# Conditioning in two channel halves, with weight chunks between the conditioning chunks

## The edit

The first conditioning pairs are taken in another order (`ada_block`), so that the first two pairs hold shift and scale of channels 0 to 511 and the next two those of channels 512 to 1023. The tokens' scaling, and the first two projection chunks (`win_early`), are done in these two halves, the first as soon as two pairs are in. The loads follow: the first weight chunk comes behind four conditioning chunks, the second behind six, and later weight and conditioning chunks alternate. The other 28 chunks are spread over the projections `w` = 2 to 10 in another way, and their pairs rotate over PSUM banks 5, 6 and 7 (`ADA_BANKS`); `ada_turned` is called at other places to match. GpSimd's loads of the norm's rows move behind its mask of the spatial weights, and the modulation of the second half of layer 0 moves from `w` = 5 to `w` = 8.

```diff
--- before.py
+++ after.py
@@ -95,11 +95,11 @@
     NALL = DEPTH * NADA
 
 
-    GROUPS = {(0, 3): 2, (1, 0): 2}
+    GROUPS = {}
     for w in range(2, NWIN - 1):
         tok = WIN_ORDER[w] // 2 in (1, 4)
-        if w < 5:
-            GROUPS.update({(w, 0): 2, (w, 2): 2} if tok else {(w, 0): 2, (w, 1): 2})
+        if w in (4, 6, 8, 9, 10):
+            GROUPS.update({(w, 0): 2, (w, 2 if tok else 1): 2})
         else:
             GROUPS.update({(w, 1): 2})
     LATE = 4
@@ -111,14 +111,11 @@
     assert n == NEARLY
 
 
-    order = [("ada", i) for i in range(8)] + [("w", 0), ("w", 1), ("ada", 8)]
-    order += [("w", 2), ("ada", 9), ("w", 3), ("ada", 10), ("ada", 11)]
-    a = ADA_A + 4
-    for w in range(NWIN - 2):
-        n = sum(c for (v, _), c in GROUPS.items() if v == w + 2)
-        order += [("ada", i) for i in range(a, a + n // 2)] + ([("w", w + 4)] if w + 4 < NWIN else [])
-        order += [("ada", i) for i in range(a + n // 2, a + n)]
-        a += n
+    order = [("ada", i) for i in range(4)] + [("w", 0), ("ada", 4), ("ada", 5), ("w", 1), ("ada", 6), ("ada", 7)]
+    order += [("w", 2), ("ada", 8), ("w", 3), ("ada", 9), ("ada", 10), ("w", 4), ("ada", 11), ("w", 5)]
+    for w in range(6, NWIN):
+        order += [("ada", 3 * w - 6 + j) for j in range(3)] + [("w", w)]
+    order += [("ada", i) for i in range(3 * NWIN - 6, NEARLY)]
 
     late = {split_index["gate", 0, 1]: NEARLY, split_index["win", 1, WIN_ORDER[2]]: NEARLY + LATE}
     for i in range(NWIN, NSPLIT):
...
@@ -411,9 +408,14 @@
         def tiled(ap):
             return ap.rearrange("(k p) n -> p k n", p=P)
 
+        def ada_block(p):
+
+            return (0, 2, 1, 3)[p] if p < ADA_A // 2 else p % (NADA // 2)
+
         def chunk_source(kind, l, c):
             if kind == "ada":
-                return tiled(w_ada[l])[:, c % 2 * KD // 2:(c % 2 + 1) * KD // 2, c // 2 * 2 * CW:(c // 2 + 1) * 2 * CW]
+                b = ada_block(l * (NADA // 2) + c // 2)
+                return tiled(w_ada[l])[:, c % 2 * KD // 2:(c % 2 + 1) * KD // 2, b * 2 * CW:(b + 1) * 2 * CW]
             if kind == "win":
                 return tiled(w_in[l])[:, :, c * CW:(c + 1) * CW]
             if kind == "wout":
...
@@ -638,13 +640,13 @@
                 return u_mm.sem, u_mm.at(c, 1)
             return d_mm.sem, d_mm.at(c, KD - 1)
 
-        FREE_7 = group_ada[5, 1][0] // 2
+        ADA_BANKS = (6, 7, 6, 7, 4, 5, 6, 5, 6, 7, 5, 6, 7, 6, 7, 6, 7, 6)
+        FREE_7 = ADA_BANKS.index(7, ADA_A // 2)
+        assert len(ADA_BANKS) == NEARLY // 2 and FREE_7 == group_ada[6, 0][0] // 2
 
         def ada_bank(p):
 
-            if p >= NEARLY // 2:
-                return (5, 6, 7)[p % 3]
-            return (6, 5 if ADA_A // 2 <= p < FREE_7 else 7)[p % 2]
+            return ADA_BANKS[p] if p < NEARLY // 2 else (5, 6, 7)[p % 3]
 
         ada_wide = wide[:, 2 * CW - P:2 * CW]
 
...
@@ -735,10 +737,39 @@
                                         wh[:, kk, cols], wl[:, kk, cols], kk == 0, kk == KD - 1)
                         if kk == KD - 1:
                             last.then_inc(proj.sem, 1)
-                    ada_group(l, 0, kk)
                     if l and kk in (5, 7):
                         ada_turn()
-                ada_group(l, 1, 0)
+                n_proj[0] += 4
+
+            def win_early():
+
+                def part(w, wh, wl, kk):
+                    for m in range(2):
+                        cols = slice(m * P, (m + 1) * P)
+                        last = split_mm(bank[1 + 2 * w + m][:, 0:T], act_hi[:, kk, :], act_lo[:, kk, :],
+                                        wh[:, kk, cols], wl[:, kk, cols], kk == 0, kk == KD - 1)
+                        if kk == KD - 1:
+                            last.then_inc(proj.sem, 1)
+
+                chunk0 = split_chunk(("win", 0, WIN_ORDER[0]))
+                for kk in range(KD // 2):
+                    if kk % 2 == 0:
+                        pe.wait_ge(h_lo.sem, h_lo.at(0, kk // 2))
+                    part(0, *chunk0, kk)
+                ada_turn()
+                ada(6)
+                chunk1 = split_chunk(("win", 0, WIN_ORDER[1]))
+                part(1, *chunk1, 0)
+                part(1, *chunk1, 1)
+                ada(7)
+                part(1, *chunk1, 2)
+                ada_turn()
+                part(1, *chunk1, 3)
+                for kk in range(KD // 2, KD):
+                    if kk % 2 == 0:
+                        pe.wait_ge(h_lo.sem, h_lo.at(0, kk // 2))
+                    part(0, *chunk0, kk)
+                    part(1, *chunk1, kk)
                 n_proj[0] += 4
 
             def win(l, w):
@@ -837,26 +868,26 @@
                 last = pe.transpose(bank[3][:, kk * NC:(kk + 1) * NC], crow[:, kk * P:(kk + 1) * P], ident[0:NC, 0:NC])
             last.then_inc(first_T.sem, 1)
             pe.wait_ge(first_read.sem, 1)
-            for i in range(ADA_A):
+            for i in range(4):
                 ada(i)
-                if 3 <= i < 6:
-                    turn_x(2 * (i - 3))
-                    turn_x(2 * (i - 3) + 1)
-                if i == 5:
-                    pe.wait_ge(rows_in.sem, 16 * NROWS)
-                    for l in range(DEPTH):
-                        last = pe.transpose(bank[4][:, l * NV:(l + 1) * NV], vrow[:, l, :], ident[0:NV, 0:NV])
-                    last.then_inc(first_T.sem, 1)
             ada_turn()
+            for n in range(2 * NT):
+                turn_x(n)
+            pe.wait_ge(rows_in.sem, 16 * NROWS)
+            for l in range(DEPTH):
+                last = pe.transpose(bank[4][:, l * NV:(l + 1) * NV], vrow[:, l, :], ident[0:NV, 0:NV])
+            last.then_inc(first_T.sem, 1)
+            ada(4)
+            ada(5)
 
             for l in range(DEPTH):
                 for w in range(NWIN):
                     if w == 0:
-                        win_first(l)
+                        win_early() if l == 0 else win_first(l)
                     elif w > 1:
                         win(l, w)
...
@@ -1332,12 +1363,12 @@
                 act.wait_ge(h2_T.sem, i + 1)
                 act.activation(tok_hi[:, t, 512 * half:512 * half + 512], bank[1 + i % 4][:, :], ACT.Copy).then_inc(h2_hi.sem, 1)
 
-            def modulated(l, i, out):
+            def modulated(l, i, out, quarters=range(4)):
 
                 sh, sc = 3 * KD * i, 3 * KD * i + KD
-                for a in range(4):
+                for a in quarters:
                     if (l, i) == (0, 0):
-                        act.wait_ge(mod_read.sem, mod_read.at(0, 0))
+                        act.wait_ge(mod_read.sem, mod_read.at(0, 0) - 1 + a // 2)
                     else:
                         act.wait_ge(xn_ready.sem, xn_ready.at(l if i else l - 1, 4 * (1 - i) + a))
                     if i and a == 0:
@@ -1354,8 +1385,6 @@
                         act.wait_ge(hp_ready.sem, hp_ready.at(l, 4 * i + a))
                         act.wait_ge(hs_ready.sem, hs_ready.at(l, 4 * i + a))
                         act.activation(act_hi[:, ks, :], out[:, ks, :], ACT.Copy).then_inc(h_hi.sem, 1)
-                        if (l, i, a) == (0, 0, 0):
-                            make_hi(1)
                     elif a in (1, 2):
                         ada_rows(NALL - LATE + 2 * a - 1)
 
@@ -1370,27 +1399,27 @@
 
             act.wait_ge(crow_in.sem, 16 * 2)
             act.activation(crow[:], crow[:], ACT.Silu).then_inc(crow_silu.sem, 1)
-            for i in range(6):
-                ada_rows(i)
+            ada_rows(1)
+            ada_rows(3)
+            make_hi(0)
+            modulated(0, 0, hmix, (0, 1))
+            ada_rows(5)
             act.wait_ge(vec_ready.sem, 1)
-
             act.activation(lt[:, 2:4, :], lt[:, 0:2, :], ACT.Exp).then_inc(lt_exp.sem, 1)
-            ada_rows(6)
+            make_hi(1)
             ada_rows(7)
-            make_hi(0)
+            modulated(0, 0, hmix, (2, 3))
             evs = [0]
             for l in range(DEPTH):
-                modulated(l, 0, hmix)
                 base = split_index[("win", l, WIN_ORDER[0])]
                 if l:
+                    modulated(l, 0, hmix)
                     make_hi(base + 2)
                     for i in range(NEARLY + LATE, NEARLY + 2 * LATE):
                         ada_rows(i)
                 for w in range(NWIN):
                     make_hi(min(base + w + 2, base + NWIN - 1))
                     what, half = WIN_ORDER[w] // 2, WIN_ORDER[w] % 2
-                    for i in [j for kk in range(KD) for j in group_ada.get((0, kk), [])] if (l, w) == (0, 0) else []:
-                        ada_rows(i)
                     for m in range(NT if what in (1, 4) else 2):
                         act.wait_ge(proj.sem, evs[0] + 1)
                         b = bank[1 + evs[0] % NEV if evs[0] % NEV < 4 else 1 + evs[0] % 2]
@@ -1406,9 +1435,6 @@
                             func = {0: ACT.Gelu, 2: ACT.Silu, 3: ACT.Sigmoid, 5: ACT.Silu}[what]
```

(95 more changed lines are left out.)

## What the kernel has to compute

```python
c_act = jax.nn.silu(c)
for l in range(DEPTH):                                  # DEPTH = 2
    mod = jnp.einsum('bd,de->be', c_act, w_ada[l]) + b_ada[l]
    sh1, sc1, gt1, sh2, sc2, gt2 = [m[:, None, :] for m in jnp.split(mod, 6, axis=-1)]
    h = x * (1.0 + sc1) + sh1
    y, s_new, vn = token_mixer(h, ...)                  # begins with proj = h @ w_in
    x = layer_norm(ALPHA * x + gt1 * y, ln1_w[l], ln1_b[l])
    h = x * (1.0 + sc2) + sh2
    f_out = moe_swiglu(h, ...) if l % 2 else swiglu(h, ...)
    x = layer_norm(ALPHA * x + gt2 * f_out, ln2_w[l], ln2_b[l])
```

## Where the time went without the edit

| | before |
|---|---|
| time, median of 3 runs (lowest to highest) | 1555.37 us (1552.8 to 1558.49) |
| profiled execution: its own time | 1557.03 us |
| profiled execution: span in the profile | 1555.3 us |
| TensorE matmul busy | 1482.9 us, 95% |
| TensorE weight load busy | 1288.6 us, 83% |
| VectorE busy | 1171.3 us, 75% |
| ScalarE busy | 904.9 us, 58% |
| HBM traffic over the span | 267 GB/s |

### Its profile

One profiled execution on the slowest core, in us unless ns is written; L12 is line 12 of the kernel. 1 busy time (PEld: TensorE's weight loads), 2 busy tenths in 40 slices (PEclk: granted clock), 3 DMA queues, 4 the chain that ended last, 5 costly groups with the idle time before them and its releaser, 6 DMA issues.

```text
span 1555.3 us, 24714 instructions
## 1 busy us (share of the span) xinstructions
PE 1482.9 (95%) x9774; PEld 1288.6 (83%) x9774; DVE 1171.3 (75%) x1272; ACT 904.9 (58%) x853; POOL 47.0 (3%) x84
## 2 busy tenths in 40 slices
PE   5899999999998999997999999999999999999995
PEld 4789987999997899875788888888878888888874
DVE  2444777656558666766988889888898888988988
ACT  2445455433333656535767677676776776767763
POOL 2000000000000100001000000000000000000000
PEclk9899989999999899998999999999999999999998
DMA  9997636544443832244999999999999999999994
GB/s 330 352 374 258 204 116 224 170 143 132 159 163 110 263 110 81 75 150 148 354 350 360 334 353 351 331 368 335 343 348 336 353 344 336 359 343 366 345 364 170
DMA packets 217751, 416.21 MB, mean 268 GB/s; under 512 B 7923, under 2 KB 79773, under 8 KB 217638
## 3 DMA queue, kind: packets, MB, share of 16 engines
q1 hardware_dynamic: 214086, 402.31, 74.5%
q0 software_dynamic: 3552, 12.33, 2.8%
HBM read 407.79 MB, written 6.82 MB: 267 GB/s over the span
## 4 chain that ended last, share of the span: by engine, by line
PE 54%; DVE 4%; issue 1%; DMA 1%; ACT 1%; DVEq 0%; ACTq 0%
PE bank L675 15%; PE bank L677 15%; PE bank L676 15%; PE bank L1111 1%; PE bank L1149 1%; PE bank L678 1%; DVE w_lo L1658 1%; PE bank L679 1%; PE bank L680 1%; DMA raw_ring<-in_e_gate_dram 1%; PE bank L776 1%; PE bank L1192 1%; PE bank L1193 1%; DMA raw_ring<-in_e_down_dram 1%; PE bank L1058 0%
## 5 line engine op out<-in xcount | busy, mean ns | idle before, releaser
L1658 DVE TENSOR_TENSOR w_lo<-raw_ring,w_hi 128x2048 fp32r<-128x2048 f32 x265 | 606.3, 2290 | 96.5 <-ACT w_hi L1369 95.7
L1369 ACT ACTIVATE w_hi<-raw_ring 128x2048 fp32r<-128x2048 f32 x266 | 510.6, 1919 | 238.2 <-PE bank L677 213.9
L675 PE MATMUL bank<-w_hi,xg_hi 128*128 128x512 f32 (+1 forms) x768 | 293.2, 382 | 2.2 <-DVE w_lo L1658 2.2
L677 PE MATMUL bank<-w_hi,xg_lo 128*128 128x512 f32 (+1 forms) x768 | 288.9, 376 | 0.0
L676 PE MATMUL bank<-w_lo,xg_hi 128*128 128x512 f32 (+1 forms) x768 | 288.8, 376 | 0.0
L678 PE MATMUL bank<-act_hi,w_hi 128*128 128x320 f32 x736 | 232.4, 316 | 10.3 <-DVE act_lo L1711 8.1
L679 PE MATMUL bank<-act_lo,w_hi 128*128 128x320 f32 x736 | 228.4, 310 | 0.0
L680 PE MATMUL bank<-act_hi,w_lo 128*128 128x320 f32 x736 | 228.3, 310 | 0.0
L1649 DVE TENSOR_TENSOR w_lo<-raw_ring,w_hi 128x2048 fp32r<-128x2048 f32 x65 | 148.6, 2286 | 84.8 <-ACT w_hi L1291 84.6
L677 PEld LDWEIGHTS bank<-w_hi,xg_lo 128*128 128x128 f32 x768 | 144.3, 188 | 29.3
L675 PEld LDWEIGHTS bank<-w_hi,xg_hi 128*128 128x128 f32 x768 | 144.4, 188 | 28.0 <-DVE w_lo L1658 1.7
(11 more groups left out here) (337 smaller groups left out, 1892.2 us busy)
## 6 DMA issues: line engine op xcount, KB each, us to landing
raw_ring<-in_e_gate_dram SPq DMA_DIRECT2D x90, 1024.0 KB, 5.2
raw_ring<-in_e_up_dram SPq DMA_DIRECT2D x90, 1024.0 KB, 5.7
raw_ring<-in_e_down_dram SPq DMA_DIRECT2D x88, 1024.0 KB, 5.2
raw_ring<-in_w_ada_dram SPq DMA_DIRECT2D x30, 1024.0 KB, 7.2
raw_ring<-in_w_in_dram SPq DMA_DIRECT2D x24, 1024.0 KB, 9.4
raw_ring<-in_w_ff_gate_dram SPq DMA_DIRECT2D x11, 1024.0 KB, 5.3
raw_ring<-in_w_ff_up_dram SPq DMA_DIRECT2D x11, 1024.0 KB, 5.3
raw_ring<-in_w_ff_down_dram SPq DMA_DIRECT2D x11, 1024.0 KB, 4.9
```

Source lines behind the costliest of these rows:

```text
L675: pe.matmul(out, xh, wh, start=start, stop=False)
L677: return pe.matmul(out, xl, wh, start=False, stop=stop)
L1369: act.activation(w_hi[:, (NSPLIT + i) % SPL, :], raw[:, s, :], ACT.Copy).then_inc(hi_ready.sem, 1)
L1658: dve.tensor_tensor(w_lo[:, r, :], raw[:, s, :], w_hi[:, r, :].bitcast(F32), ALU.subtract).then_inc(lo_ready.sem, 1)
```

## Timing with the edit

Change in run time: +0.84%.

| | before | after |
|---|---|---|
| time, median of 4 runs (lowest to highest) | 1555.61 us (1552.8 to 1558.49) | 1569.43 us (1564.75 to 1570.42) |
| ratio to before, 95% interval | | 1.0084 (1.0067 to 1.0102) |
| profiled execution: its own time, span | 1557.03, 1555.3 us | 1564.75, 1563.0 us |
| first matmul behind layer 0's projections starts at | 188.68 us | 199.72 us |

A forecast was written before the change was run, and what follows sets the result against it. Loads were taken to set the pace for the first 40 us, then TensorE through layer 0's projections; 7 us plus 3 us saved, less 1 us of new waits, gave 9 us less: 1546 us (1538 to 1553).

The forecast's parts named there:

- The stall of up to 3.1 us on the gathering should go with the third bank and the later pairs, 3 us saved: Stretch 80 to 100 us: TensorE's idle time at VectorE's gathering of a pair should go, saving 3 us.
- New waits in the two-part start and among the levels give back perhaps 1 us: In the two-part start and among the levels, new waits were to take back perhaps 1 us of the saving.
- the strongest rival that the prediction named: Late last conditioning chunks, pairs' sums queued behind VectorE's levels: TensorE waits 10 us more, 1557 us; same 0.14, slower 0.09.
- Half of the first 96 matmuls done early, 7 us saved, the second half at 45 to 47 us: First two projection chunks: 48 matmuls done before the second half starts at 45 to 47 us, about 7 us saved.
- From there TensorE is the busiest engine, so idle time saved reaches the end: From the first projection to the end of layer 0's projections: TensorE nearly always busiest, so idle time removed should reach the end.

## Looking back

### Why the prediction was wrong

The prediction was 1546 us (1538 to 1553), faster; the kernel took 1569.43 us, 0.84% slower.

**Main cause.** In the changed kernel the projections `w` = 8, 9 and 10 carry two conditioning pairs each, and there the pairs have two PSUM banks in turn. The first pair of `w` = 9 or 10 needs the bank of the first pair of the projection before. VectorE frees it with a copy of 0.2 us, but that copy is written behind VectorE's other work for the new projection, which itself comes behind VectorE's work for the projection before: 8.6 us of work from 149.85 to 158.46 us at the longest wait. So TensorE does one tile, 24 matmuls or about 3.5 us, and stands still: 6.7 us at `w` = 9 and 4.0 us at `w` = 10, and with two shorter waits of this kind (1.8 us at `w` = 5, 0.7 us at `w` = 8) 13.1 us in all, against 4.0 before. With nothing changed but the place of these copies, at the start of VectorE's work for the projection, the waits fell to 3.3 us, the projections ended 11.9 us earlier, and the kernel took 1554.7 us, the time of the kernel before. Whether a third bank in `w` = 8 to 10, with the copies left where they are, would do as much was not run.

**The stall of up to 3.1 us on the gathering should go with the third bank and the later pairs, 3 us saved**: this step failed. The old stall went, but the third bank serves only up to `w` = 6; in `w` = 8 to 10 two banks are left, and the change put twice as many pairs there. In the kernel before, one pair per projection left the copy a whole projection of slack, and TensorE had no idle time at all between 140 and 180 us; where it too had two pairs per projection on two banks, in `w` = 2 and 3, it waited 0.9 and 3.1 us, the very stall that was to go. I read the new banks as more room and did not follow one bank from use to use.

**New waits in the two-part start and among the levels give back perhaps 1 us**: this is the term that was mis-sized. The new waits are 9.1 us more for the gathering, 2.8 us for ScalarE's copy of a tile and 1.9 us at the third projection, 13.8 us in all. The granted clock, full from 140 to 180 us before, was 0.87 and 0.93 in the two stretches of 20 us with the long waits. One half of the strongest rival that the prediction named came true: VectorE's in-order queue held the pairs' sums behind other work, that for the levels among it. The other half, that the last conditioning chunks land too late, did not, for the second half started when it should. The rival was priced at 10 us more, 1557 us in all, and "slower" was given a chance of 0.09.

**Half of the first 96 matmuls done early, 7 us saved, the second half at 45 to 47 us**: this held. The second half started at 45.93 us. With the copies moved and each weight chunk from `w` = 6 on fetched ahead of its conditioning chunks the kernel took 1549.82 us, 0.35% below the kernel before; with the early half then taken away it took 1556.6 us. So the early half is worth about 7 us; in the traces the third projection starts 6.7 us later without it (63.20 against 56.54 us in the changed kernel).

**From there TensorE is the busiest engine, so idle time saved reaches the end**: what the early half saved did reach the end, for without it the profiled span grew from 1546.0 to 1554.6 us. But that TensorE stays the engine that others wait for was taken over from the kernel before; in `w` = 8 to 10 the change left VectorE's copy no slack, and TensorE waited for it.

**What the prediction did not see: the order of the loads.** From `w` = 6 on each weight chunk is fetched behind three conditioning chunks, and these wait for ring slots that come free only when chunks of an earlier group have been multiplied. ScalarE's longest wait for a weight chunk, 5.4 us, was for one that was issued at 74.81 us, behind a conditioning load that had to wait until 74.40 us; its copy of a projection tile for TensorE came right behind. These are issues of the weight queue (SPq) and rows of ScalarE in the changed kernel (start, duration):

```profile
74.40 0.37 SPq L463 DMA_DIRECT2D st<-in_w_ada_dram  x1
74.81 1.67 SPq L463 DMA_DIRECT2D raw_ring<-in_w_in_dram  x1
...
83.86 1.91 ACT L1322 ACTIVATE w_hi<-raw_ring 128x2048 fp32r<-128x2048 f32 x1 [5.42 <-DMA raw_ring<-in_w_in_dram]
```

Two chunks later the same is seen again:

```profile
92.60 0.37 SPq L463 DMA_DIRECT2D kdsp<-in_w_ada_dram  x1
102.15 0.37 SPq L463 DMA_DIRECT2D raw_ring<-in_w_ada_dram  x1
102.57 0.51 SPq L463 DMA_DIRECT2D raw_ring<-in_w_in_dram  x1
```

This weight chunk was held until 102.57 us by a conditioning chunk whose slot came free when TensorE was through with an older one (multiplied from 101.02 us, itself after a wait of 1.8 us for the gathering). ScalarE waited for weights 13.3 us in all from 60 to 190 us, against 4.6 us before, with the copies of projection tiles behind these waits in its order. Fetching the weight chunk first took ScalarE's waits away; alone it gave 1561.29 us and moved the end of the projections by 3.0 us. On top of the moved copies it brought that end from 187.87 to 179.87 us, and 6.1 us of these 8.0 lie behind the start of the third projection. So the two troubles overlap: a late weight chunk costs less while TensorE waits for a bank anyway.

The Trainium skill states, in "PSUM — Partial Sum Buffer", section "Engine vs sequencer instructions", that the queues of ScalarE and VectorE are strictly first in, first out. The trace agrees: the copy of 0.18 us whose input was turned by about 146.8 us ran at 158.46. In "Perfetto Trace Analysis", section "Optimization Strategy", the Trainium skill reads repeated gaps on the engine that should be saturated as a possible lack of buffers. Here the gaps of 13.1 us were at a buffer, yet with the same banks they fell to 3.3 us by moving the copy that frees one.

### What to carry to other kernels

Where work is respread over a pipeline, follow each shared buffer from one use to the next: which instruction frees it, what stands ahead of that instruction in its engine's order, and how much work the waiting engine has until then. A copy that frees a buffer belongs ahead of long work that nobody waits for yet, and in one queue the transfer needed soonest belongs ahead of those that still wait for a slot. A gain at the start of a stage can be real, 7 us here, and be paid back more than twice over in the same stage: with the two later troubles mended the projections ended 19.9 us earlier (179.87 against 199.72 us), 18.0 us of it between the start of the third projection and that end.

### What the runs showed of the hardware

TensorE's matmuls followed each other 0.15 us apart at the end of the early half; after a wait of 2.7 us they started again 0.27 us apart (46.37 to 46.63 us in the changed kernel), at the lower of TensorE's two clocks (granted clock 0.66 from 45 to 50 us), and were back at 0.15 us by 49.4 us. Some eleven matmuls at 0.12 us more cost about 1.3 us beyond the wait. But the wait alone does not bring this: in the kernel with the copies moved and the weight chunks fetched first, after the same wait of 2.72 us in the same place, the matmuls went on 0.15 us apart (granted clock 1.00 from 45 to 50 us). What made the difference between the two executions stays open.

```profile
45.55 0.41 PE L680 MATMUL bank<-act_hi,w_hi 128*128 128x320 f32 x1 [2.72 <-DVE act_lo L1834]
45.80 0.31 PE L681 MATMUL bank<-act_lo,w_hi 128*128 128x320 f32 x1
45.95 0.31 PE L682 MATMUL bank<-act_hi,w_lo 128*128 128x320 f32 x1
```

After the long waits the lower clock was seen again: the pair behind the wait of 6.67 us took 3.38 us for its 64 matmuls, the one behind the wait of 1.80 us (at 101.02 us) 1.95 us. The profile's own column is not always the better reading: from 30 to 35 us of the changed kernel it gives a granted clock of 1.00, while the first projection's matmuls there start 0.27 us apart.
